# Index-weight columns as stationary operand of plain fp32 products, in a two-block kernel on eight cores

## Chip, cores and metric

One Trainium2 chip, eight cores, one program launched on all of them. The metric is the device time of the slowest core in microseconds; the time before is the median of three runs, 2118.48 us (2071.76 to 2203.22). Each core works the whole first block redundantly for all 256 tokens and then its own 32 tokens of the second block.

## The reference, cut to what matters

Two transformer blocks follow each other. The first has two layers over x (256 tokens, 2048 wide). In each layer

```python
u = rms_norm(h, norm_g[i])
z = u @ w_in[i]
(c_q, c_kv, k_rope, g_a, q_b, k_b, v_b, q_idx, k_idx, w_idx, g_b,
 q_c, k_c, v_c, g_c) = split_cols(z, IN_SPLITS)
...
rel = relu(einsum('bqhd,bkd->bqhk', qib, ki))
score = einsum('bqhk,bqh->bqk', rel, wb)      # wb: the eight w_idx columns
top_val, top_idx = lax.top_k(score, n_sel)
```

The eight columns `w_idx` of z (one per index head) weigh the index scores that choose 64 keys for each query. z is 7176 wide: fourteen chunks of 512 columns, and these eight. The second block (retention, mLSTM, product-key experts) is not touched.

## The kernel before, in words

All matrix weights of the layers come from HBM as a stream of pieces of 1 MB: a chunk of 512 output columns for four k blocks of 128 rows (`PIECE_KT` = 4); four pieces make a chunk. A ring of four SBUF buffers takes them in a fixed order (`RING`), SyncE issuing each load when the buffer's last user has counted up `piece_used` (L803). Pieces of w_ada for the second block are mixed into the ring at fixed slots (`ADA_SLOTS`: in slots 1, 2, 3, 5, 7, 8, 10, 11 ...); those are summed by VectorE (`ada_sum`, L300 and L302) or by TensorE.

Large products are done in split form: every fp32 operand is a high part rounded to fp32r and a low part, and `product` (L253 to L257) issues three matmuls: high x high, high x low, low x high. For each piece ScalarE rounds the high part (`split`, L1674, two halves) and VectorE subtracts it (L2149, two halves); TensorE waits for each half (`piece_low`).

A layer is a list of slots (`LAYER_PIECES`), one piece each: 56 of w_in, then w_out, then the gate. Slots 0 to 7 are pieces 0, 1, 2 of chunk 0, pieces 0, 1, 2 of chunk 1, piece 3 of chunk 0, piece 3 of chunk 1. The text calls slot q's weights piece q. In each slot every engine does its part of the stream and then a `side` step written by hand for that slot: turns, attention, evacuations. VectorE splits piece q and then runs `side(q)` and the ada sum of slot q; TensorE multiplies piece q and then runs `side(q)`, so VectorE is ahead of TensorE. In `side`, slot `evac_at(0)` = 8 evacuates chunk 0, slot 11 inverts the rms sums for the query and key columns (L2162, L2163), slot 12 applies them and TensorE turns those columns.

The tokens are the stationary operand: for k block k and token half s, `tile_pair` gives 128 x 128 of x, high (in `h_r`) and low (in `act_r`), and 512 weight columns move. In the slots of chunk 0 (0, 1, 2, 6) each k block is followed by the same with the eight index-weight columns moving, for both halves (`products`, L1233 to L1238): six matmuls of 8 columns behind six of 512. Their own split (`tail_high`, `tail_low`) is made by ScalarE (L1924 for layer 0, L1892 for layer 1) and VectorE (L2571, L2522). The result stands in PSUM bank 6 (tokens x 8, two halves) and VectorE scales it with the rms factor into z in slot 8 (L2384). Slot 26 uses it.

The second block has products of another form that the prediction uses: `gate_rows` (L1279 to L1288) takes 16 gate columns as stationary operand in plain fp32, k blocks side by side in four strips of 32 array columns (`tile_position`), 256 tokens moving; `sum_gates` (L1290) adds the four strips with a selecting matrix.

Of the kernel before, what the change touches and what calls it, by code (L numbers as in the profile page):

```python
# [7 lines left out]
F32 = mybir.dt.float32  # L8
# [3 lines left out]
ALU = mybir.AluOpType  # L12
# [4 lines left out]
P = 128  # L17
D = 2048
TOK = 256
OWN = TOK // N_CORES  # L20
GROUPS = P // OWN
NT = TOK // P
KT = D // P
PIECE_KT = 4
CHUNK = 512
PIECE = PIECE_KT * CHUNK
PIECES = 4
# [125 lines left out]
def build_program(nc, t):  # L153
    ctx = ExitStack()
    with ctx:
# [3 lines left out]
        def sem(name):  # L159
            return ctx.enter_context(nc.semaphore(name))  # L160
# [241 lines left out]
        W_TAIL = 2496  # L402
        tail_high = zt_r[:, 0, W_TAIL:W_TAIL + P].rearrange("p (k n) -> p k n", k=KT)
        tail_low = zt_r[:, 1, W_TAIL:W_TAIL + P].rearrange("p (k n) -> p k n", k=KT)

# [293 lines left out]
        tail_made = sem("tail_made")  # L699
        x_square = sem("x_square")  # L700
        wi_full = sem("wi_full")
        wi_read = sem("wi_read")
        a_square = sem("a_square")
# [234 lines left out]
        def _(pe):  # L938
# [3 lines left out]
            for n, (name, l) in enumerate(STAGES):  # L942
                begin(pe, n, () if name in FLOWING or name == "peer" else ALL)
                if name == "layers":
# [177 lines left out]
                    def side(l, q):  # L1122
                        if q == 12:
                            pe.wait_ge(a_normed, l + 1)
                            pe.wait_ge(wi_read, l + 1)
# [76 lines left out]

                    def products(l, q, blocks):
# [4 lines left out]
                        if blocks[0] == 0:  # L1208
# [8 lines left out]
                            if q == 0:  # L1217
                                pe.wait_ge(tail_made, 2 * (l + 1))
                                if l:
                                    pe.wait_ge(em_read, 8 * l)  # L1220
                        elif c == 0:
                            pe.wait_ge(tile_low, TILES(l, "mixed", 7))
                        for kk in blocks:
# [9 lines left out]
                            if name_ == "in" and c == 0:  # L1233
                                for s in range(NT):
                                    mm = product(pe, ps[:, 6, s * IDX_HEADS:(s + 1) * IDX_HEADS], tile_pair(l, name_, k, s),
                                                 (tail_high[:, k, :], tail_low[:, k, :]), k == 0 and s == 0, k == KT - 1 and s == 1)
                                if k == KT - 1:
                                    mm.then_inc(wi_full, 1)  # L1238
# [426 lines left out]
        def _(sc):  # L1665
            for n, (name, l) in enumerate(STAGES):
                begin(sc, n, () if name in FLOWING else ALL)
                if name == "layers":
# [134 lines left out]
                    def side(l, q):  # L1803
# [87 lines left out]
                        if q == 85 and l + 1 < DEPTH:  # L1891
                            sc.copy(tail_high, wtail[:, l + 1]).then_inc(tail_made, 1)  # L1892
# [31 lines left out]
                    sc.copy(tail_high, wtail[:, 0]).then_inc(tail_made, 1)  # L1924
# [210 lines left out]
        def _(dve):  # L2135

            for n, (name, l) in enumerate(STAGES):
# [5 lines left out]
                elif name == "layers":  # L2143
# [231 lines left out]
                    def side(l, q):  # L2375
# [4 lines left out]
                        elif q == evac_at(0):  # L2380
                            keep_z(l, 0)
                            dve.wait_ge(wi_full, l + 1)
                            for s in range(NT):
                                a = dve.tensor_scalar(zt[:, s, WI0:WI0 + IDX_HEADS], ps[:, 6, s * IDX_HEADS:(s + 1) * IDX_HEADS], x_inv[:, s:s + 1], None, ALU.mult)  # L2384
                            a.then_inc(wi_read, 1)
# [717 lines left out]
```

## Time and profile before

| | us |
|---|---|
| runs: lowest, median, highest | 2071.76, 2118.48, 2203.22 |
| profiled execution, span of its slowest core (core 2); the page gives no other time of it | 2092.9 |
| span of its fastest core (core 4) | 2043.5 |
| PE busy, of the span | 1796.7 (86%) |
| DVE busy | 1135.0 (54%) |
| ACT busy | 696.5 (33%) |
| HBM read over the span | 246 GB/s |

A span runs from the first to the last instruction of a core. PE is TensorE, DVE VectorE, ACT ScalarE, SP SyncE. A row of a timeline is start, length, engine, line, operation, output <- inputs, and in brackets the engine's idle time ahead of it and what ended it. Lengths of matmuls overlap, since they are pipelined: the distance between two starts is what one costs. The granted clock is the share of TensorE's full 2.4 GHz.

### The profile page before, as it was taken

What the parts mean: (1) busy time and instruction counts of PE and PEld (TensorE: products, weight loads), DVE (VectorE), ACT (ScalarE), POOL (GpSimd) and SP (SyncE); (2) the same over time, 40 slices, a digit from 0 to 9 for tenths busy, and PEclk for the clock granted to TensorE, in tenths of its full rate; (3) what the DMA queues carried; (4) which work ended last, traced back from release to release, by engine and by line L of the source; (5) the groups of instructions that cost most, each with busy time, mean ns of one, the idle gap of its engine ahead of it and who ended that gap; (6) DMA issues with size and microseconds to landing.
All of it is one profiled execution on the core that took longest, in us unless ns stands there. A gap on an engine that the chain in (4) does not pass through costs nothing. (4 is left out here: it accounts for less than half of the span.)

```text
span 2092.9 us, 23241 instructions; the slowest of 8 cores (2043.5 to 2092.9 us)
## 1 busy us (share of the span) xinstructions
PE 1796.7 (86%) x9345; PEld 1296.0 (62%) x9345; DVE 1135.0 (54%) x2079; ACT 696.5 (33%) x1141; POOL 108.3 (5%) x132
## 2 busy tenths in 40 slices
PE   6999999999789998999999988999987966554544
PEld 5778777778667777777778767777863441131111
DVE  4565366667566757646658657785133430055333
ACT  4232434545334433244546333463031210011001
POOL 0000000000000000000000000001000000013321
PEclk8878889999899999999999999999997986665555
DMA  5863346767677687445776777753699999989998
GB/s 172 270 228 141 129 152 231 241 236 247 221 247 256 225 279 267 166 158 200 244 254 225 241 260 249 261 207 121 224 312 345 339 335 345 339 264 262 340 339 285
DMA packets 74810, 515.82 MB, mean 246 GB/s; under 512 B 8688, under 2 KB 9088, under 8 KB 14544
## 3 DMA queue, kind: packets, MB, share of 16 engines
q1 hardware_dynamic: 59696, 422.44, 58.0%
q0 software_dynamic: 15008, 91.91, 13.7%
q8 instruction: 74, 1.21, 0.2%
q14 instruction: 32, 0.26, 0.0%
HBM read 511.95 MB, written 2.36 MB: 246 GB/s over the span
## 5 line engine op out<-in xcount | busy, mean ns | idle before, releaser
L2149 DVE TENSOR_TENSOR ring_r<-ring,high_r 128x1024 fp32r<-128x1024 f32 x352 | 415.1, 1221 | 259.4 <-ACT high_r L1674 257.4
L1674 ACT CAST high_r<-ring 128x1024 fp32r<-128x1024 f32 x352 | 351.4, 1049 | 458.8 <-DMA ring<-in_stream_dram 458.3
L255 PE MATMUL ps<-high_r,h_r 128*128 128x512 f32 x1056 | 445.0, 421 | 26.7 <-DVE ring_r L2149 26.3
L256 PE MATMUL ps<-ring_r,h_r 128*128 128x512 f32 x1056 | 428.0, 405 | 0.0
L257 PE MATMUL ps<-high_r,act_r 128*128 128x512 f32 x1024 | 415.3, 406 | 0.0
L255 PEld LDWEIGHTS ps<-high_r,h_r 128*128 128x128 f32 x1056 | 208.7, 198 | 106.8 <-issue 40.0
L256 PEld LDWEIGHTS ps<-ring_r,h_r 128*128 128x128 f32 x1056 | 209.1, 198 | 40.8 <-issue 1.3
L257 PEld LDWEIGHTS ps<-high_r,act_r 128*128 128x128 f32 x1024 | 202.6, 198 | 43.9
L302 DVE SCALAR_TENSOR_TENSOR wsmall<-ring,cols,wsmall 128x512 f32<-128x512 f32 x240 | 180.3, 751 | 49.7 <-DMA ring<-in_stream_dram 42.7
L255 PE MATMUL ps<-high_r,z_r 128*128 128x512 f32 x320 | 133.9, 418 | 18.2 <-DVE ring_r L2149 18.0
L257 PE MATMUL ps<-high_r,z_r 128*128 128x512 f32 x352 | 139.9, 397 | 0.0
L1651 PE MATMUL ps<-high,act 128*32 128x512 f32 x248 | 57.4, 1012 | 94.0 <-DMA high<-in_up_dram,z 74.4
L2987 DVE CUSTOM_DVE_ANT_0 act<-ring,ps 128x1024 f32<-128x1024 f32 x62 | 73.3, 1219 | 113.3 <-DMA ring<-in_down_dram,z 113.2
L256 PE MATMUL ps<-ring_r,z_r 128*128 128x512 f32 x320 | 130.3, 407 | 0.0
L1340 PE MATMUL ps<-high,z 128*32 128x512 f32 x400 | 70.5, 774 | 29.8 <-DMA high<-in_stream_dram 29.8
L1340 PE MATMUL ps<-ring,z 128*32 128x512 f32 x400 | 69.2, 753 | 28.6 <-DMA ring<-in_stream_dram 25.7
L255 PEld LDWEIGHTS ps<-high_r,z_r 128*128 128x128 f32 x320 | 62.1, 194 | 36.7 <-issue 20.2
L1986 ACT COPY z<-ps 128x512 f32<-128x512 f32 x25 | 14.6, 584 | 210.4 <-PE ps L1340 210.4
L1651 PEld LDWEIGHTS ps<-high,act 128*32 128x32 f32 x248 | 7.0, 136 | 115.9 <-ACT act L2129 59.2
L257 PEld LDWEIGHTS ps<-high_r,z_r 128*128 128x128 f32 x352 | 68.2, 194 | 16.4
L256 PEld LDWEIGHTS ps<-ring_r,z_r 128*128 128x128 f32 x320 | 62.3, 195 | 14.3 <-issue 1.4
L2128 ACT ACTIVATE z<-z 128x1 f32<-128x1 f32 x32 | 9.4, 295 | 161.1 <-DVE z L2987 160.7
(509 smaller groups left out, 2383.2 us busy)
## 6 DMA issues: line engine op xcount, KB each, us to landing
ring<-in_stream_dram SPq DMA_DIRECT2D x340, 1024.0 KB, 6.8
high<-in_stream_dram SPq DMA_DIRECT2D x60, 1024.0 KB, 20.9
r<-in_w_ple_dram POOLq DMA_DIRECT2D x8, 512.0 KB, 7.6
act<-in_w_uq_dram POOLq DMA_DIRECT2D x6, 576.0 KB, 11.7
act<-in_w_ukv_dram POOLq DMA_DIRECT2D x4, 768.0 KB, 9.7
act<-in_x_dram SPq DMA_DIRECT2D x4, 512.0 KB, 11.9
act<-in_x_dram POOLq DMA_DIRECT2D x4, 512.0 KB, 8.3
first_layer<-act POOLq DMA_DIRECT2D x1, 2048.0 KB, 11.7
```

The lines of the kernel that those rows point to most:

```text
L255: pe.matmul(out, lhs[0], rhs[0], start=start, stop=False)
L256: pe.matmul(out, lhs[0], rhs[1], start=False, stop=False)
L257: return pe.matmul(out, lhs[1], rhs[0], start=False, stop=stop)
L302: s = dve.scalar_tensor_tensor(mod_rows, w, by, mod_rows, ALU.mult, ALU.add)
L1340: mm = pe.matmul(ps[32 * q:32 * q + 32, own_bank(c), :], tiles(k), buf(i)[:, q * CHUNK:(q + 1) * CHUNK], start=(j == 0), stop=(j == PIECES ...
L1651: mm = pe.matmul(ps[32 * g:32 * g + 32, 6, :], hid_cols[:, tok, :], buf(i)[:, g * CHUNK:(g + 1) * CHUNK], start=(tok == 0), stop=(tok == O ...
L1674: sc.copy(high[:, b, half], ring[:, b, half]).then_inc(piece_high[b], 1)
L1986: a = sc.copy(part(c), ps[:, own_bank(c), :])
L2128: chain(sc, "act", sc.activation(hidden[:, tok:tok + 1], dots[:, tok, 0:1], ACT.Gelu, bias=dots[:, tok, 1:2]))
L2149: dve.tensor_tensor(ring_r[:, b, half], ring[:, b, half], high[:, b, half], ALU.subtract).then_inc(piece_low[b], 1)
L2987: dve.tensor_tensor_reduce(junk[u % 2], buf(i)[:, e * 1024:(e + 1) * 1024], ps[:, 2 * (u % 3):2 * (u % 3) + 2, :].rearrange("p b n -> p (b ...
```

## The change

The eight columns become the stationary operand (128 x 8) in plain fp32 products, the 256 tokens move: for each piece of chunk 0 four k blocks go to four strips of the array, once with the high part of x and once with the low part, read as plain fp32. They are issued behind the piece's own products, not between its k blocks. The result is 8 heads x 256 tokens in four partial sums at partitions 0, 32, 64, 96 of bank 6. VectorE copies it to SBUF in slot 8; TensorE adds the strips and turns it to tokens x 8 with two products against `sel16` in slot 10 (`add_index_weights`); VectorE scales it in slot 11. The split of the eight columns goes. Semaphore `tail_made` goes; `wi_summed` and `wi_kept` are new. TensorE's turns of slot 12 and slot 26 wait for `wi_kept`.

```diff
@@ -399,9 +399,7 @@
         norm_c_sq = r2[:, 3072:4352].rearrange("p (t h d) -> p t h d", t=NT, h=C_HEADS)
         norm_c_in = zt[:, :, QC0:QC0 + C_HEADS * HD].rearrange("p t (h d) -> p t h d", h=C_HEADS)
         x_inv = st[:, 74:76]
-        W_TAIL = 2496
-        tail_high = zt_r[:, 0, W_TAIL:W_TAIL + P].rearrange("p (k n) -> p k n", k=KT)
-        tail_low = zt_r[:, 1, W_TAIL:W_TAIL + P].rearrange("p (k n) -> p k n", k=KT)
+        wi_parts = zt[:, 0, 5888:5888 + TOK]
 
         x_high_k, x_low_k = (lambda k: h_r[:, k * TOK:(k + 1) * TOK]), (lambda k: act_r[:, k * TOK:(k + 1) * TOK])
 
@@ -696,10 +694,11 @@
         x_loaded = [sem(f"x_loaded{e}") for e in range(4)]
         ple_loaded = sem("ple_loaded")
         h_spilled = sem("h_spilled")
-        tail_made = sem("tail_made")
         x_square = sem("x_square")
         wi_full = sem("wi_full")
         wi_read = sem("wi_read")
+        wi_summed = sem("wi_summed")
+        wi_kept = sem("wi_kept")
         a_square = sem("a_square")
         a_normed = sem("a_normed")
         hd_full = sem("hd_full")
@@ -1120,9 +1119,11 @@
                         mm.then_inc(em_full, 1)
 
                     def side(l, q):
-                        if q == 12:
+                        if q == 10:
+                            add_index_weights(l)
+                        elif q == 12:
                             pe.wait_ge(a_normed, l + 1)
-                            pe.wait_ge(wi_read, l + 1)
+                            pe.wait_ge(wi_kept, l + 1)
                             turn_blocks(4, [columns(CQ0), columns(CQ0 + P)]).then_inc(turn_full, 1)
                             turn_blocks(5, [columns(CQ0 + 2 * P), columns(CKV0)]).then_inc(turn_full, 1)
                             turn_blocks(6, [columns(CKV0 + P), (kd[:, 0, :], kd[:, 1, :])]).then_inc(turn_full, 1)
@@ -1200,6 +1201,26 @@
                             return [(q - 1, (2, 3)), (q, (2, 3))]
                         return [(q, range(PIECE_KT))]
 
+                    def index_weights(l, j):
+
+                        if l and j == 0:
+                            pe.wait_ge(em_read, 8 * l)
+                        for i, x_part in enumerate((x_high_k, x_low_k)):
+                            for g in range(4):
+                                k = PIECE_KT * j + g
+                                mm = pe.matmul(ps[32 * g:32 * g + IDX_HEADS, 6, 0:TOK], wtail[:, l, k, :], x_part(k).bitcast(F32),
+                                               start=(i == 0 and j == 0), stop=(i == 1 and j == PIECES - 1), tile_position=(0, 32 * g))
+                        if j == PIECES - 1:
+                            mm.then_inc(wi_full, 1)
+
+                    def add_index_weights(l):
+
+                        pe.wait_ge(wi_read, l + 1)
+                        for s in range(NT):
+                            mm = pe.matmul(ps[:, 6, TOK + s * IDX_HEADS:TOK + (s + 1) * IDX_HEADS], wi_parts[:, s * P:(s + 1) * P], sel16[:, 0:IDX_HEADS],
+                                           start=True, stop=True)
+                        mm.then_inc(wi_summed, 1)
+
                     def products(l, q, blocks):
 
                         name_, c, j = LAYER_PIECES[q]
@@ -1214,10 +1235,6 @@
                                 pe.wait_ge(tile_low, TILES(l, "h1", 2 * (j + 1)))
                             if j == 0 and (l or name_ != "in" or c >= 2):
                                 pe.wait_ge(evac[par], EVAC0[f"{name_}{l}"] + c // 2 * 2)
-                            if q == 0:
-                                pe.wait_ge(tail_made, 2 * (l + 1))
-                                if l:
-                                    pe.wait_ge(em_read, 8 * l)
                         elif c == 0:
                             pe.wait_ge(tile_low, TILES(l, "mixed", 7))
                         for kk in blocks:
@@ -1230,12 +1247,8 @@
                                              k == 0, k == (11 if name_ == "out" and c < 2 else KT - 1))
                             if kk == PIECE_KT - 1:
                                 mm.then_inc(piece_used[b], 1)
-                            if name_ == "in" and c == 0:
-                                for s in range(NT):
-                                    mm = product(pe, ps[:, 6, s * IDX_HEADS:(s + 1) * IDX_HEADS], tile_pair(l, name_, k, s),
-                                                 (tail_high[:, k, :], tail_low[:, k, :]), k == 0 and s == 0, k == KT - 1 and s == 1)
-                                if k == KT - 1:
-                                    mm.then_inc(wi_full, 1)
+                        if name_ == "in" and c == 0:
+                            index_weights(l, j)
 
                     for e in range(4):
                         pe.wait_ge(x_loaded[e], 16)
@@ -1888,8 +1901,6 @@
                             e = (q - GATE_SLOT - 5) // 4
                             if e < (4 if l + 1 < DEPTH else 3):
                                 sigmoid_gate(l, e)
-                        if q == 85 and l + 1 < DEPTH:
-                            sc.copy(tail_high, wtail[:, l + 1]).then_inc(tail_made, 1)
                         if q >= 80 and q % 4 == 0 and q < 96:
                             e = (q - 80) // 4
                             if l + 1 < DEPTH:
@@ -1921,7 +1932,6 @@
                     sc.activation(st[:, 64:68], st[:, 68:72], ACT.Exp).then_inc(lam_exp, 1)
                     for e in range(4):
                         round_x(0, e, (2 * e, 2 * e + 1))
-                    sc.copy(tail_high, wtail[:, 0]).then_inc(tail_made, 1)
                     for q in range(3):
                         split(0, q)
                     for e in range(4):
@@ -2380,14 +2390,17 @@
                         elif q == evac_at(0):
                             keep_z(l, 0)
                             dve.wait_ge(wi_full, l + 1)
-                            for s in range(NT):
-                                a = dve.tensor_scalar(zt[:, s, WI0:WI0 + IDX_HEADS], ps[:, 6, s * IDX_HEADS:(s + 1) * IDX_HEADS], x_inv[:, s:s + 1], None, ALU.mult)
-                            a.then_inc(wi_read, 1)
+                            dve.tensor_copy(wi_parts, ps[:, 6, 0:TOK]).then_inc(wi_read, 1)
                         elif q - 2 in IN_LAST:
                             keep_z(l, IN_LAST.index(q - 2))
                         if q == 10:
                             rope_key(l)
                         elif q == 11:
+                            dve.wait_ge(wi_summed, l + 1)
+                            for s in range(NT):
+                                a = dve.tensor_scalar(zt[:, s, WI0:WI0 + IDX_HEADS], ps[:, 6, TOK + s * IDX_HEADS:TOK + (s + 1) * IDX_HEADS],
+                                                      x_inv[:, s:s + 1], None, ALU.mult)
+                            a.then_inc(wi_kept, 1)
                             dve.wait_ge(a_square, l + 1)
                             inverse(rs[:, 40:44], rs[:, 8:12])
                         elif q == 12:
@@ -2423,7 +2436,7 @@
                         for m, i in heads_at(q, 6):
                             at_finish(l, m, i)
                         if q == 26:
-                            dve.wait_ge(wi_read, l + 1)
+                            dve.wait_ge(wi_kept, l + 1)
                             add_index(l, 0, range(IDX_HEADS))
                         elif q in (29, 30):
                             add_index(l, 1, range(4 * (q - 29), 4 * (q - 29) + 4))
@@ -2517,9 +2530,6 @@
                                     a.then_inc(a_normed, 1)
                             elif q - 2 in C_TURN_AT:
                                 split_ctx(C_TURN_AT.index(q - 2))
-                        if q == 85 and l + 1 < DEPTH:
-                            dve.wait_ge(tail_made, 2 * l + 3)
-                            dve.tensor_tensor(tail_low, wtail[:, l + 1], tail_high, ALU.subtract).then_inc(tail_made, 1)
                         if l + 1 < DEPTH and q >= 80 and q % 4 == 0 and q < 96:
                             split_x(l + 1, (q - 80) // 4, (4, 5))
                         for a0, slots in enumerate(ADA_SLOTS):
@@ -2567,8 +2577,6 @@
                     dve.wait_ge(consts, 16 * 3)
                     for e in range(4):
                         split_x(0, e, (2 * e, 2 * e + 1))
-                    dve.wait_ge(tail_made, 1)
-                    dve.tensor_tensor(tail_low, wtail[:, 0], tail_high, ALU.subtract).then_inc(tail_made, 1)
                     for q in range(3):
                         split(0, q)
                     dve.wait_ge(lam_exp, 1)
```

## Rows read from the trace of the kernel before

**Rows 1.** Cores: span and granted clock of cores 2 and 4.
```profile
core 2: 2092.9 us, clock 0.873
...
core 4: 2043.5 us, clock 0.898
```

**Rows 2.** Windows of core 2: busy, counts, granted clock, DMA share, GB/s.
```profile
24.00:43.00 19.00, 18.79 (x59) 15.92 (x59) 9.13 (x15) 9.67 (x20) 0.70 (x1) 0.50 0.39 129
...
58.00:81.00 23.00, 20.41 (x78) 16.44 (x79) 14.71 (x20) 8.57 (x10) 0.69 (x2) 0.88 0.93 283
...
757.00:787.00 30.00, 26.50 (x133) 21.74 (x133) 19.61 (x25) 13.86 (x20) 1.96 (x4) 1.00 0.95 317
24.00:786.00 762.00, 732.36 (x3258) 581.77 (x3259) 458.49 (x773) 297.94 (x455) 11.61 (x18) 0.90 0.64 219
```

**Rows 3.** Waits of PE, 24 to 786 us: total us, times, longest.
```profile
PE ps L255 <- DVE ring_r L2149: 32.7, 15, 7.3
```

**Rows 4.** Timeline of PE, piece 0 of layer 0: start, length, instruction.
```profile
24.21 0.77 PE L255 MATMUL ps<-high_r,h_r 128*128 128x512 f32 x1 [3.93 <-DVE ring_r L2149]
...
28.04 0.77 PE L255 MATMUL ps<-high_r,h_r 128*128 128x512 f32 x1
...
31.88 0.77 PE L255 MATMUL ps<-high_r,h_r 128*128 128x512 f32 x1
```

**Rows 5.** Timeline of PE, later: blocks with and without the index products.
```profile
47.45 0.48 PE L255 MATMUL ps<-high_r,h_r 128*128 128x512 f32 x1
...
49.51 0.48 PE L255 MATMUL ps<-high_r,h_r 128*128 128x512 f32 x1
...
59.04 0.39 PE L255 MATMUL ps<-high_r,h_r 128*128 128x512 f32 x1
...
60.40 0.39 PE L255 MATMUL ps<-high_r,h_r 128*128 128x512 f32 x1
```

**Rows 6.** Timeline of PE, the gate rows of the second block.
```profile
1444.44 0.65 PE L1286 MATMUL ps<-h_r,wsmall 128*16 128x256 f32 x8
...
1450.93 0.65 PE L1287 MATMUL ps<-act_r,wsmall 128*16 128x256 f32 x8
1451.50 0.50 PE L255 MATMUL ps<-high_r,h_r 128*128 128x512 f32 x1
```

**Rows 7.** Groups of PE: plain fp32 products of 256 columns, all 128 rows out.
```profile
L981 PE MATMUL ps<-z,act 128*128 128x256 f32 x120 | 29.7, 408 | 0.0
```

**Rows 8.** Windows of core 0, then core 4, 43 to 48 us, columns as in 2.
```profile
43.00:48.00 5.00, 5.00 (x16) 4.13 (x16) 2.75 (x4) 0.00 (x0) 0.00 (x0) 0.50 0.05 21
...
43.00:48.00 5.00, 5.00 (x29) 4.30 (x29) 1.22 (x2) 0.00 (x0) 0.00 (x0) 1.00 0.29 64
```

**Rows 9.** Timeline of PE, layer 1: clock low, then full.
```profile
1211.91 0.77 PE L255 MATMUL ps<-high_r,z_r 128*128 128x512 f32 x1 [5.64 <-DVE ring_r L2149]
...
1217.16 0.52 PE L255 MATMUL ps<-high_r,z_r 128*128 128x512 f32 x1
```

**Rows 10.** Timeline of PE: products that waited for their split, layers 0 and 1.
```profile
58.24 0.50 PE L255 MATMUL ps<-high_r,h_r 128*128 128x512 f32 x1 [0.38 <-DVE ring_r L2149]
...
66.31 0.50 PE L255 MATMUL ps<-high_r,h_r 128*128 128x512 f32 x1 [2.35 <-DVE ring_r L2149]
...
759.11 0.47 PE L255 MATMUL ps<-high_r,h_r 128*128 128x512 f32 x1 [0.91 <-DVE ring_r L2149]
...
778.58 0.47 PE L255 MATMUL ps<-high_r,h_r 128*128 128x512 f32 x1 [2.19 <-DVE ring_r L2149]
```

**Rows 11.** Groups: the sum of gate parts, the index evacuation, a 256-column copy.
```profile
L1293 PE MATMUL ps<-sel,wsmall 128*128 128x16 f32 x8 | 1.0, 252 | 0.0
...
L2384 DVE TENSOR_SCALAR z<-ps,st 128x8 f32<-128x8 f32 x4 | 0.7, 218 | 0.0
...
L2406 DVE COPY z<-ps 128x256 f32<-128x256 f32 x2 | 0.8, 416 | 0.0
```

**Rows 12.** DVE: the ada sum of slot 11 in layer 0, then the group of splits.
```profile
121.37 3.12 DVE L302 SCALAR_TENSOR_TENSOR wsmall<-ring,cols,wsmall 128x512 f32<-128x512 f32 x4 [1.56 <-DMA ring<-in_stream_dram]
...
L2149 DVE TENSOR_TENSOR ring_r<-ring,high_r 128x1024 fp32r<-128x1024 f32 x352 | 415.1, 1221 | 259.4 <-ACT high_r L1674 257.4
```

## Prediction

> **What bounds the kernel now.** I read the cores first, then the windows by stage, then the waits of PE, then its timeline where the index products stand. The cores show which one sets the time: core 2, at 2092.9 us; core 4 is done after 2043.5 [rows 1]. The windows show that in layer 0 PE works 732.36 of 762 us, so that PE is the bound of a layer as a whole; but between 58 and 81 us, and again between 757 and 787, the DMA share is 0.93 and 0.95 [rows 2], so that right behind the index products the weight stream is nearly full as well. The waits show what little PE loses: 32.7 us in 15 waits, all for the low half of a weight piece (line 2149) [rows 3]. That wait is a loop: a buffer is free when PE has used its piece, then the new piece is loaded, split by ACT and DVE, and used. So time that PE saves shifts the loop too, and is kept until the stream can't go faster.
>
> **What goes.** In layer 0 the first piece is worked at the low clock (0.50 of full, 1.2 GHz, over 24 to 43 us [rows 2]): its blocks start at 24.21, 28.04 and 31.88, 3.84 us each [rows 4]. At full clock (2.4 GHz) a block with index products takes 49.51 - 47.45 = 2.06 us, and six products of 512 columns alone take 60.40 - 59.04 = 1.36 us [rows 5], 0.227 each. So the six products of eight columns and the slower restart behind them cost 0.70 us a block at full clock. Sixteen blocks a layer: 11.2 us a layer at full clock, more at the low one.
>
> **What comes.** Eight plain fp32 products a piece, 256 columns moving, four strips of 32 array columns side by side. The gate rows of the second block have this form, with 16 stationary columns: 64 calls (two records a call) from 1444.44 to 1451.50 [rows 6], 7.06 us, 0.110 us each. A piece then costs 8 x 0.110 = 0.88 us, a layer 3.5 us. The gate rows take both parts of one strip in a row and the new loop goes round the strips first, so I don't expect it to be dearer. The bound on the other side is a product that overlaps with none: the 60 calls (120 records) of 256 columns with all 128 rows out take 29.7 us, 0.495 us each [rows 7], 4.0 us a piece.
>
> The Trainium skill (TensorE: Matmul & The Clock Gate, "Measured speedup vs the span model") puts packing four strips at 3.07 times for row tiles and three column strips at 2.38 times, less than their number. By it a product would cost an estimated 0.495 / 3.07 = 0.161 us and the gain would be 64 x 0.051 = 3.3 us smaller. The gate rows at 0.110 speak for fuller overlap, so this rule stays out of my sum.
>
> **The clock.** The low stretch at the start lasts until 43 us on core 2; on core 0 the clock is still 0.50 between 43 and 48, on core 4 it is 1.00 there [rows 8]. Where PE starts low in plain 512-column products, as at 1211.91 after a wait of 5.64, twelve products bring it to full clock: it is at 1217.16 the first time shorter [rows 9], 5.25 us. Before the rise PE did nothing there but products of 512 columns; at the start it did products of 512 and of eight columns in turn. With the eight-column ones gone I take 5.25 us low from 24.21 on, 0.4375 a product. If it stays low as long as before, I lose what that gives (priced below).
>
> **The sum, layer 0.** Before: piece 1 is freed in its last block (47.45 + 1.43 = 48.88), piece 2 in the fourth block after 49.51 (49.51 + 3 x 2.06 + 1.43 = 57.1); PE waits 0.38 until 58.24 for piece 3 and 2.35 until 66.31 for piece 4 [rows 10]. So the loop from free to use is 9.4 and 9.2 us. After: piece 0 takes 5.25 + 12 x 0.227 = 7.97, done at 32.2; index 0.88; piece 1 5.45, free at 38.5; index; piece 2 free at 44.8; index, PE ready at 45.7 instead of 57.86, 12.1 earlier. Piece 3 is tied to the loop: 38.5 + 9.4 = 47.9, 10.4 earlier, with a new wait of 2.2 us. Piece 4: 44.8 + 9.2 = 54.0, 12.3 earlier. The DMA share of 0.93 behind that says that not all of it is kept: between 10.4 and 12.3 I take 11. The fourth index piece (slot 6) gives 4 x 0.70 - 0.88 = 1.9 more.
>
> **The sum, layer 1.** The clock is full there. Piece 0 is free 3 x 0.70 = 2.1 us earlier, piece 1 7 x 0.70 - 0.88 = 4.0, and PE is ready for piece 3 12 x 0.70 - 3 x 0.88 = 5.8 earlier. Piece 3, which came 0.91 us late at 759.11, follows piece 1: 4.0. The stream is at 0.95 from 757 on, and PE waits 2.19 at 778.58 [rows 10]; if the stream gains only what its start does it is 2.1. I take 3.0 there, and 1.9 for the fourth piece.
>
> **Smaller parts.** The two new sums of index parts (add_index_weights) are of the form of the gate sums, 4 calls in 1.0 us [rows 11]: 0.25 each, 0.5 a layer, on PE's path. On DVE a copy of 256 columns (0.42) replaces two evacuations (2 x 0.22) [rows 11] and those two come again in slot 11. There DVE now waits for PE's slot 10, with the inverse, the ada sum (3.12) and the split of piece 12 (first half 1.22 [rows 12]) queued behind it. From the end of PE's slot 10 that is 0.5 + 0.44 + 3.12 + 1.22 = 5.3 and the inverse, against 0.5 + 5.45 that PE still has before it needs the split: covered, by half a microsecond; uncovered it costs a wait of that size. PE's own wait for the copy is on DVE's slot 8, two pieces back. The split of the tail (ACT and DVE, once a layer) goes; in layer 0 it stands ahead of the first ring split, I take 0.2 us.
>
> Sum: layer 0 11 + 1.9 - 0.5 + 0.2 = 12.6, layer 1 3.0 + 1.9 - 0.5 = 4.4: 17 us. The span of core 2 goes from 2092.9 to 2076. The runs shown are 2071.76, 2118.48 and 2203.22, so that execution lies between the lowest and the median; I take the 17 us off the median: 2101.5 us. A difference of 2% (42 us) is about what a measurement of this kernel can tell from none.
>
> **Rivals.**
> The clock stays low as long as before (chance 0.2). Speaks for it: the stretch's length varies from core to core as if something else set it. Then PE works until 43 us at the low clock: 24.21 + 24 x 0.4375 = 34.7, index at twice its price 1.76, about 15 products by 43, the last 9 at 0.227: piece 1 free at 45.1 instead of 48.88, piece 2 at 51.4 instead of 57.1. Layer 0 gives 3.8 to 5.7, less DMA, 5 + 1.9 - 0.3; with layer 1 11 us: 2107.5.
>
> The stream takes the gain (0.2). For it: 0.93 and 0.95 right behind, and cold spells of PE may follow the new waits. Against it: the DMA engines stand at a share of 0.39 between 24 and 43 us [rows 2]. Then only the earlier start of the stream counts: piece 0 was free at 24.21 + 3 x 3.84 + 6 x 0.4375 = 38.4 and is free at 32.2, 6.2 us, less 2.6 for a new spell (half of 5.25) in layer 0; 2.1 in layer 1; less 1.0 for the sums of parts: 4.7 us, 2113.8.
>
> The strips don't overlap (0.05), and the kernel is slower. A product then costs 0.495 [rows 7]: 64 x (0.495 - 0.110) = 24.6 us against 17, 7.6 slower: 2126. It turns from a gain into a loss above 0.110 + 17 / 64 = 0.38 us a product. The gate rows, in the same form, speak against it. It would also be the case in which the change does not do what it says.
>
> Chance of the forecast: 0.55.
>
> **How the numbers follow.** The gain reaches from 4.7 to 22 us (22 when the stream keeps all of 12.3 and 5.8 and the fourth pieces give 1.9 each), 2096.5 to 2113.8. The runs themselves spread by more: the lowest lies 47 below the median, so the range reaches down to 2071.76 - 20 = 2052, and up to the slower rival, 2126. All cases lie within 2% (42 us); I leave 0.04 for faster and 0.02 for slower.
>
> **What would show it.** PE's first product of piece 3 near 48 instead of 58.24; the granted clock at 1.00 by 31 us on every core; eight products of a piece in 0.9 us; a wait of about 2 us for the third piece in both layers; layer 1 shorter by 4 to 5 us between its first product and slot 12. A block of index products above 1.5 us a piece, or a clock of 0.50 past 35 us, would make the sum wrong; so would a wait of PE or DVE at slots 10 to 12 that was not there.

## The result, and the profile after

The changed kernel takes 2061.4 us against 2073.72 us for the kernel before (medians of twenty runs each): ratio 0.9941 [0.9919, 0.9963], 12.3 us less (7.7 to 16.8). The forecast was 17 us less, called no change that a measurement could tell. The measurement tells it. Two of the three runs behind the 2118.48 of before were disturbed ones, so the level of the forecast was 45 us too high; the gain is what can be judged.

The cores of the profile after, first the one that the prediction followed, then the fastest (of before: [rows 1]):

```profile
core 2: 2059.1 us, clock 0.896
...
core 4: 2035.1 us, clock 0.899
```

Windows of core 2 (busy time and count of PE, weight loads, DVE, ACT, POOL; granted clock; DMA share; GB/s), to be held against [rows 2]; the start now lies at 27.00 instead of 24.21:

```profile
27.00:50.00 23.00, 22.67 (x120) 16.18 (x120) 12.26 (x19) 11.16 (x22) 1.26 (x2) 0.88 0.55 186
50.00:73.00 23.00, 17.45 (x65) 13.90 (x66) 15.43 (x19) 7.97 (x9) 0.53 (x1) 0.85 0.77 252
714.00:750.00 36.00, 30.43 (x139) 24.00 (x137) 20.07 (x27) 12.59 (x19) 2.15 (x4) 0.91 0.96 327
```

PE's clock at the start is 0.88 instead of 0.50. But in layer 1 (714 to 750) PE stands idle for 5.6 of 36 us and the clock is 0.91, with the DMA engines at 0.96.

PE's timeline, core 2, the opening of layer 0 (start, length, instruction, and in brackets the wait ahead of it):

```profile
27.00 0.77 PE L255 MATMUL ps<-high_r,h_r 128*128 128x512 f32 x1 [4.86 <-DVE ring_r L2159]
...
41.93 0.62 PE L1211 MATMUL ps<-h_r,wsmall 128*8 128x256 f32 x8
42.37 0.62 PE L1211 MATMUL ps<-act_r,wsmall 128*8 128x256 f32 x8
42.91 0.51 PE L255 MATMUL ps<-high_r,h_r 128*128 128x512 f32 x1
...
50.94 0.50 PE L255 MATMUL ps<-high_r,h_r 128*128 128x512 f32 x1 [1.27 <-DVE ring_r L2159]
...
61.28 0.80 PE L255 MATMUL ps<-high_r,h_r 128*128 128x512 f32 x1 [4.61 <-DVE ring_r L2159]
```

The eight products (sixteen records) of a piece take 0.98 us from 41.93 to the next block; four strips take 0.44 (41.93 to 42.37). Piece 3 (at 50.94) starts 23.9 us after the layer's first product (34.0 before: 58.24 - 24.21), piece 4 (at 61.28) 34.3 (42.1 before). The length of 0.80 at 61.28 instead of 0.50 is a product at the low clock: the granted clock fell to 0.50 at 59.9 us, during the wait of 4.61 ahead of it, and stayed there until 66.7.

The same in layer 1, which starts at 691.75 on this core (732.53 before). Piece 4 and piece 8, after, and both of them before:

```profile
723.79 0.80 PE L255 MATMUL ps<-high_r,h_r 128*128 128x512 f32 x1 [5.57 <-DVE ring_r L2159]
...
753.92 0.79 PE L255 MATMUL ps<-high_r,h_r 128*128 128x512 f32 x1 [3.58 <-DVE z L2187]
```

```profile
765.21 0.50 PE L255 MATMUL ps<-high_r,h_r 128*128 128x512 f32 x1 [0.40 <-DVE ring_r L2149]
...
793.82 0.50 PE L255 MATMUL ps<-high_r,h_r 128*128 128x512 f32 x1 [0.39 <-DVE z L2177]
```

Two waits of 0.4 us have become 5.57 and 3.58, with a low clock behind both. Piece 4 starts 32.0 us into the layer; before it started 32.7 us into it.

To compare kernels I take two stages from the timelines of all eight cores: from PE's first 512-column product of a layer to its first turn of slot 12, median over the cores, and beside it PE's waits in the stage. They hold all that the change touches but the scaling's reader in slot 26 and the split of the eight columns, which is gone (ahead of layer 0 and in slot 85).

| kernel (one profile each) | layer 0 (waits) | layer 1 (waits) | time, ratio to before |
|---|---|---|---|
| before | 106.3 (7.7) | 97.9 (9.1) | |
| before, again (r9) | 106.1 (9.4) | 96.4 (8.4) | 0.9985 [0.9947, 1.0024] |
| after | 96.9 (11.1) | 97.6 (12.4) | 0.9941 [0.9919, 0.9963] |
| after, again (r5) | 96.0 (11.8) | 97.2 (12.3) | 0.9993 [0.9955, 1.0032] |

So the whole gain lies in layer 0: 9.4 us (10.1 in the second pair), and layer 1 gains 0.3 (-0.8). Two profiles of one kernel differ by up to 1.5 us in a stage. In the first profile of before two cores (2 and 3) stood at a granted clock of 0.81 for 53 us of layer 0's stage; the other six have a median of 105.3, which would make the 9.4 an 8.4.

In layer 1 the change spares PE 6.8 us of work (16 blocks at 0.70, less 3.9 for the new products and 0.5 for the sums). This came back as 3 to 4 us more of waits and as low clock: it stood at 0.50 for 17.1 us of that stage, against 6.8 before (13.7 against 5.1 in the second pair, median core). Half of the 9 to 10 us more at half the clock is work lost, so by estimate the two together take some 8 us.

### The profile page after: what moved, and what is told of

It reads as the page before. It is cut to its first block, busy times and chain, and to the rows that moved or that the text cites. A ratio compares the mean times of both kernels' runs of the same rounds, so it can differ in the third digit from the quotient of the medians.

```text
span 2059.1 us, 23126 instructions; the slowest of 8 cores (2035.1 to 2059.1 us)
## 1 busy us (share of the span) xinstructions
PE 1748.6 (85%) x9289; PEld 1246.6 (61%) x9289; DVE 1135.9 (55%) x2079; ACT 696.0 (34%) x1139; POOL 108.3 (5%) x132
## 4 chain that ended last, share of the span: by engine, by line
PE 65%; DMA 26%; DVE 5%; ACT 2%; issue 1%; SPq 0%; POOL 0%; POOLq 0%; ACTq 0%; DVEq 0%
PE ps L255 16%; PE ps L256 15%; PE ps L257 15%; DMA ring<-in_stream_dram 9%; DMA high<-in_stream_dram 9%; DMA high<-in_up_dram,z 8%; PE ps L1353 2%; DVE ring_r L2159 2%; PE ps L1497 1%; PE ps L287 1%; PE ps L980 1%; ACT high_r L1687 1%; PE ps L1118 1%; PE ps L1373 1%; PE ps L1054 1%
## 5 line engine op out<-in xcount | busy, mean ns | idle before, releaser
L255 PE MATMUL ps<-high_r,h_r 128*128 128x512 f32 x1056 | 433.6, 411 | 36.8 <-DVE ring_r L2159 31.8
L256 PE MATMUL ps<-ring_r,h_r 128*128 128x512 f32 x1056 | 419.0, 397 | 0.0
L257 PE MATMUL ps<-high_r,act_r 128*128 128x512 f32 x1024 | 406.4, 397 | 0.0
L255 PEld LDWEIGHTS ps<-high_r,h_r 128*128 128x128 f32 x1056 | 202.5, 192 | 118.2 <-issue 36.4
L256 PEld LDWEIGHTS ps<-ring_r,h_r 128*128 128x128 f32 x1056 | 202.8, 192 | 41.1 <-issue 0.7
L257 PEld LDWEIGHTS ps<-high_r,act_r 128*128 128x128 f32 x1024 | 196.0, 191 | 43.1
L1664 PE MATMUL ps<-high,act 128*32 128x512 f32 x248 | 54.9, 970 | 96.9 <-DMA high<-in_up_dram,z 96.9
L1996 ACT COPY z<-ps 128x512 f32<-128x512 f32 x25 | 14.6, 584 | 207.6 <-PE ps L1353 207.6
## 6 DMA issues: line engine op xcount, KB each, us to landing
act<-in_w_ukv_dram POOLq DMA_DIRECT2D x4, 768.0 KB, 10.3
```

Of the source, the lines that this page charges most:

```text
L255: pe.matmul(out, lhs[0], rhs[0], start=start, stop=False)
L256: pe.matmul(out, lhs[0], rhs[1], start=False, stop=False)
L257: return pe.matmul(out, lhs[1], rhs[0], start=False, stop=stop)
L1664: mm = pe.matmul(ps[32 * g:32 * g + 32, 6, :], hid_cols[:, tok, :], buf(i)[:, g * CHUNK:(g + 1) * CHUNK], start=(tok == 0), stop=(tok == O ...
```

## The experiments

Two theories are tested. For layer 0: the eight-column products between the blocks kept the clock at half, so that their kind costs more than their time. For layer 1: the weight stream, and beside it the 2 MB write of h for the second layer, set the opening, so that what PE saves becomes waits.

**The index products left out** (e1_no_index), the change otherwise whole:

```diff
                             for g in range(4):
+                                if (j, i, g) not in ((0, 0, 0), (PIECES - 1, 1, 0)):
+                                    continue
                                 k = PIECE_KT * j + g
```

> The changed kernel with the eight index products of a piece left out (two of the 32 of a layer stay; the index weights are wrong, the rest of the work is there). Read from PE's first 512-column product of a layer to its turn in slot 12, median of the eight cores: layer 0 took 106.3 us before and 96.9 after, layer 1 97.9 and 97.6. Theory S, that the weight stream sets the time of the opening of layer 1: leaving out another 3.3 us of PE's work does not shorten it, layer 1 stays at 96 to 98, and PE's waits there grow from 12.4 to 14 to 16 us. Rival P, that PE's work counts and something else of the change (the sums of parts, VectorE's wait in slot 11) costs the gain: layer 1 comes to 94 or less. Layer 0 94 to 96 by S, 93.5 by P.

Layer 0 93.4 (waits 11.1), layer 1 97.0 (12.1); its six runs (median 2087.11 against 2061.56, lowest 2056.68) gave no ratio. In layer 0 the new products still cost 2.6 to 3.5 us, as the rival had it there. In layer 1 even taking nearly all of them away gains nothing, as the theory of the stream says. The median wait there did not grow to 14 to 16 us, but four cores (2 to 5) stood at a granted clock of 0.81 for 51 to 63 us of that stage. On the four others the stage takes 97.7 with waits of 14.7, as expected. Windows of core 0, one of these, the same stretch of layer 1 in before, after and this kernel:

```profile
709.00:745.00 36.00, 34.46 (x177) 28.74 (x176) 24.00 (x31) 16.86 (x23) 2.15 (x4) 1.00 0.96 317
```

```profile
705.00:741.00 36.00, 31.13 (x143) 24.60 (x144) 22.44 (x29) 14.59 (x21) 2.15 (x4) 0.95 0.98 305
```

```profile
709.00:745.00 36.00, 32.18 (x130) 24.95 (x130) 21.78 (x29) 12.46 (x19) 2.15 (x4) 0.92 0.97 316
```

On this core the stream's rate (317, 305, 316 GB/s) and the DMA share (0.96, 0.98, 0.97) hardly differ, while the clock falls from 1.00 to 0.95 and 0.92. It is not so on all: over the eight cores the share in this stretch is 0.79 to 0.98 after the change, so that a full stream alone doesn't explain the waits.

**The old products, grouped behind the piece** (e2_before_grouped): the kernel before with its six eight-column products of each k block moved out of the loop; no product is saved.

```diff
-                            if name_ == "in" and c == 0:
+                        if name_ == "in" and c == 0:
+                            for kk in blocks:
+                                k = PIECE_KT * j + kk
```

> The kernel before with its split products of eight columns moved behind the piece's own products (24 in a row), nothing else changed, so no work is saved. Theory C, that the eight-column products between the blocks kept the clock low at the start: the clock is at 1.00 by 34 us on most cores as in the changed kernel, and layer 0 takes 98 to 101 us in place of 106.3; layer 1 stays at 98; ratio to before 0.996 to 0.998. Rival W, that all of the gain of layer 0 is saved work: the clock stays at 0.50 until 34 to 50 us, layer 0 stays at 105 to 107, ratio 1.000.

Layer 0 101.7 (8.2), layer 1 100.2 (7.7), ratio 1.0004 [0.9973, 1.0035], not the 0.996 to 0.998 expected. The first low stretch lasted 14 to 27 us in before, 3 to 27 in its second profile, 3 to 10 after the change (two profiles), and here 3 to 7 on the seven cores that show one. So layer 0 gained 4.4 to 4.6 of the 9.4 us without a product less: it is enough to take the products from between the blocks. But layer 1 lost 2.3 to 3.8, which I had not expected. Windows and timeline of core 6, in layer 0, show why:

```profile
29.00:36.00 7.00, 7.00 (x44) 6.17 (x44) 5.12 (x11) 6.19 (x14) 0.00 (x0) 0.99 0.26 78
36.00:39.00 3.00, 3.00 (x9) 2.32 (x8) 1.25 (x3) 1.50 (x5) 0.63 (x1) 0.50 0.44 178
39.00:44.00 5.00, 5.00 (x33) 4.44 (x31) 2.20 (x3) 0.00 (x0) 0.07 (x1) 0.96 0.39 118
```

```profile
32.16 0.17 PE L255 MATMUL ps<-z_r,h_r 128*128 128x8 f32 x1
...
34.64 0.25 PE L257 MATMUL ps<-z_r,act_r 128*128 128x8 f32 x1
34.75 0.48 PE L255 MATMUL ps<-high_r,h_r 128*128 128x512 f32 x1
...
36.39 0.63 PE L255 MATMUL ps<-high_r,h_r 128*128 128x512 f32 x1
```

PE is busy without a gap (7.00 of 7.00, 3.00 of 3.00), yet behind 24 products of eight columns in a row (32.16 to 34.75) the clock falls to 0.50 for 3 us. In layer 1 the same core's clock dips behind each of the first three pieces, where before kept 1.00; each of the other cores has one to three such dips in the first 32 us. So the 4.4 to 4.6 us is a net value (on core 6 itself layer 0 took 107.4), and moving the old products is no substitute for replacing them.

**A thinner stream** (e3_after_thin and e4_before_thin): the eight w_ada pieces of a layer's first slots loaded at a quarter of their bytes, in the changed kernel and in the one before. VectorE's sums read that quarter four times (not shown here).

```diff
-                sp.dma_start(ring[:, b, :], t["stream"][c, j]).then_inc(piece_full[b], 16)
+                n = CHUNK if c in THIN_ADA else PIECE
+                sp.dma_start(ring[:, b, 0:n], t["stream"][c, j][:, 0:n]).then_inc(piece_full[b], 16)
```

> The changed kernel, where the first two groups of w_ada pieces of each layer (eight pieces, slots 1 to 11) load a quarter of their bytes, and VectorE's sums of them read that quarter four times (the modulation is wrong, the number and length of VectorE's instructions are the same): 6 MB less in the opening of each layer. Theory S: the waits go with the bytes, layer 1 takes 88 to 91 us in place of 97.6 and layer 0 89 to 93 in place of 96.9. Rival Z, that PE waits for VectorE's evacuation of chunk 0 and its sums in order, not for bytes: layer 1 stays at 95 or more.

> The kernel before with the same eight pieces a layer cut to a quarter of their bytes. With e3 it gives what the change is worth when the stream is not full. Theory S: layer 1 takes 93 to 96 us here, so that the change gives 4 to 6 us there in place of 0.3, and the ratio of e3 to e4 is 0.990 to 0.993, below the 0.9941 of the kernels themselves. Rival Z: the change still gives under 2 us in layer 1.

After: 91.7 (8.0) and 92.4 (10.3), ratio 1.0014 [0.997, 1.0058]. Before: 101.1 (7.4) and 94.7 (7.5), 0.9989 [0.9949, 1.003]. Fewer bytes shorten layer 1 by 5.2 us after the change but by 3.2 before it (1.7 against its second profile), and the change is now worth 2.3 there instead of 0.3. The direction is that of the theory; the size is short of the 4 to 6 us expected, and waits of 10.3 remain. The whole times don't show it either: 0.990 to 0.993 was expected between the two. By estimate the 6 MB left out are some 20 us of a stream at 305 GB/s, and only 5 came back. Something else was still in the way.

**The write of h cut to a sixteenth** (r6_after_no_spill), one 2 MB transfer on POOL's queue (the second layer then reads x back in its place, the same number of bytes), with the kernel after once more beside it (r5_after_again):

```diff
-                            pool.dma_start(HRES.rearrange("(t p) d -> p t d", p=P), hx).then_inc(h_spilled, 16)
+                            pool.dma_start(HRES[:, 0:P].rearrange("(t p) d -> p t d", p=P), hx[:, :, 0:P]).then_inc(h_spilled, 16)
```

> The changed kernel itself, again, beside the kernel before on the chip that ran the first four experiments (there the kernel before stood at 2061.56 us, in the first comparison at 2073.72). Theory S and rivals alike: ratio 0.992 to 0.996; layer 0 96 to 98 us, layer 1 97 to 99, from PE's first product of the layer to the turn of slot 12. If it is 0.999 or more, the gain is not the same on all chips, and the readings by stage must carry the explanation.

> The changed kernel, where layer 0 writes a sixteenth of h back to HBM (128 KB in place of 2 MB) and layer 1 reads x in its place, so that the result is that of another residual. The write stands in the opening of layer 1, beside the weight stream. Theory S, refined: bytes of the write and of the w_ada pieces, not the number of steps, fill the stream there: the third piece's wait in layer 1 falls from 5 to 7 us to 3 or less, and layer 1 takes 92 to 95 us in place of 97.6; layer 0 stays at 96 to 98. Rival L, that the wait is the length of the loop from a freed buffer to a split piece: layer 1 stays at 96 or more.

The write's row among the DMA issues (KB each, median us from issue to landing), first of before, then of after, both core 2 (over all cores 7.4 to 11.7, and 10.6 to 18.7):

```profile
first_layer<-act POOLq DMA_DIRECT2D x1, 2048.0 KB, 11.7
```

```profile
first_layer<-act POOLq DMA_DIRECT2D x1, 2048.0 KB, 16.4
```

It goes out 13.0 us into layer 1 on core 4 (692.53 against 679.52; 11.3 to 13.4 on the others), and lands later now. Before, piece 4's buffer came free 24.2 us into the layer on this core, when the write had landed; after, 19.0 us into it, beside the write. The load that SyncE issues then, on core 4 before, after and with the write cut:

```profile
ring<-in_stream_dram SPq DMA_DIRECT2D x1, 1024.0 KB, 5.8
```

```profile
ring<-in_stream_dram SPq DMA_DIRECT2D x1, 1024.0 KB, 12.9
```

```profile
ring<-in_stream_dram SPq DMA_DIRECT2D x1, 1024.0 KB, 6.3
```

With the write cut, layer 1 takes 90.5 (8.0) instead of 97.2 to 97.6, layer 0 95.3 (9.8); ratio 0.9916 [0.9892, 0.9939]. 7 us of layer 1 for one transfer: more than the 2 to 5 expected. PE's timelines of all eight cores say where (layer 1, median core, us):

| | from the end of piece 2's products to piece 4 | from the layer's first product to piece 4 |
|---|---|---|
| before | 8.8 | 32.8 |
| after | 15.0 | 33.8 |
| after, stream thinned (e3) | 14.6 | 33.4 |
| after, write cut (r6) | 8.9 | 27.8 |

So it is the write and not the bytes of the w_ada pieces that holds piece 4; the w_ada pieces count later in the stage.

The kernel after ran again at 0.9993 [0.9955, 1.0032], outside the 0.992 to 0.996 expected, though its stages repeat to within 0.9 us. It ran on another chip than the first four experiments. The seven runs behind this ratio reach from 2046.7 to 2074.6 us, those of before beside them from 2056.6 to 2073.9, so that a gain of 12 us can't be told there.

**Both taken away** (r7_after_thin_no_spill, r8_before_thin_no_spill): the edits of the last two together, after and before.

> Both cuts in the changed kernel: a quarter of the bytes of eight w_ada pieces a layer, and a sixteenth of the write of h. Theory S: layer 1 takes 87 to 90 us (92.4 with the first cut alone), PE's waits there fall from 10.3 to 5 to 7; layer 0 as with the first cut alone, 90 to 93. Rival L: layer 1 stays at 91 or more and the waits at 9 or more.

> Both cuts in the kernel before. Theory S: layer 1 takes 92 to 94 us (94.7 with the first cut alone), so that the change is worth 4 to 5 us of layer 1 when the stream has room, against 0.3 in the full kernels and 2.3 with the first cut. Rival L: 2.3 or less again.

After: 92.4 (7.8) and 86.1 (5.3), ratio 0.9865 [0.9835, 0.9894]. Before: 98.1 (6.5) and 94.5 (6.6), 0.9958 [0.9944, 0.9972]. The changed kernel's layer 1 falls by 11.5 us, that of before by only 3.4 (1.9 against its second profile), and the change is worth 8.4 in layer 1. The whole times say the same: beside the same runs of before the two intervals do not meet. PE's saved work was there all along; it is the write, and behind it the stream, that took it. The 8.4 is more than the 4 to 5 expected. Piece 4 starts 5.4 us earlier (26.8 instead of 32.2 into the layer), and the fourth index piece and the sums make that 6.8 by the count of products; the other 1.6 is no more than two profiles of one kernel differ by.

**The kernel before, again** (r9_before_again), and **the write in four quarters** (r10_spill_quarters), a complete kernel: each quarter of h goes out as soon as its gate is done.

```diff
-                            pool.wait_ge(gate_used, 4 * (l + 1))
-                            pool.dma_start(HRES.rearrange("(t p) d -> p t d", p=P), hx).then_inc(h_spilled, 16)
+                            for e in range(4):
+                                cs = slice(e * CHUNK, (e + 1) * CHUNK)
+                                pool.wait_ge(gate_used, 4 * l + e + 1)
+                                pool.dma_start(HRES[:, cs].rearrange("(t p) d -> p t d", p=P), hx[:, :, cs]).then_inc(h_spilled, 16)
```

> The kernel before, profiled a second time, on a chip where the kernel before has been run beside the experiments. If layer 0 of the kernel before depends on how long the clock stays low at its start, it takes 101 to 107 us here and differs from core to core with the length of the low stretch (13 to 28 us in the first profile); layer 1 is 97 to 99. Rival: layer 0 is at 96 to 98 here, as in the changed kernel, and the change gives nothing in it on this chip. Ratio 1.000.

> The changed kernel, whose write of h to HBM is cut into four, each issued when its quarter of h is done, in place of one write of 2 MB behind the last; the result is the reference's. Theory S: three quarters of the write leave the opening of layer 1, which takes 92 to 95 us in place of 97.4 (90.5 where nearly all of the write was left out); ratio to the kernel before 0.990 to 0.995. Rival: the earlier writes hold up the stream of the last slots of layer 0 by as much, the time stays.

The same kernel against itself gives 0.9985 [0.9947, 1.0024]: about 0.4% is what such a comparison can't tell apart. Its layer 0 goes with the first low stretch: on core 1 that lasted 3 us, and layer 0 took 95.5 us there, no more than after the change. The four profiles of kernels with eight-column products between the blocks (before, r9, e4, r8) hold 32 cores: the stretch lasts over 13 us on 22 of them, 10 on two and 3 to 7 on eight. On the 72 cores of the nine profiles with wide products (after, r5, e1, e3, r6, r7, r10 to r12) it is never above 10.3.

The quarters, POOL's timeline of core 4:

```profile
602.85 0.73 POOL L886 DMA_DIRECT2D first_layer<-act  x1 [6.30 <-DVE act L2376]
635.11 0.71 POOL L886 DMA_DIRECT2D first_layer<-act  x1 [31.53 <-DVE act L2376]
660.24 0.72 POOL L886 DMA_DIRECT2D first_layer<-act  x1 [24.43 <-DVE act L2376]
686.88 0.71 POOL L886 DMA_DIRECT2D first_layer<-act  x1 [25.91 <-DVE act L2376]
```

Three of four are out before the opening of layer 1, which starts at 675.49 here. It takes 92.6 (7.8), layer 0 95.1 (10.5); ratio 0.9949 [0.9917, 0.998], as expected. From piece 2 to piece 4 it is 10.5 us instead of 15.0. In its comparison it was faster than before; the change alone was clear of 1 in one of two. Its 5 us in layer 1 is the firm part, the difference of the whole times between the two is inside their intervals.

**Evacuation of slot 8 ahead of DVE's split** (r11_side_first), for the rival that the waits for the evacuation (line 2187) cost layer 1 its gain:

```diff
-        SIDE_FIRST = range(14, 78)
+        SIDE_FIRST = (8, *range(14, 78))
```

> The changed kernel with the evacuation of chunk 0 in slot 8 ahead of the split of piece 8, on ScalarE and VectorE (it stood behind). In the changed kernel PE waits 1.3 to 3.6 us for that evacuation at slot 8 of each layer. Theory S: the piece comes late from the stream, so that the wait changes its name from the evacuation to the split and at most 1 us a layer goes: layer 1 96.5 to 98. Rival Z, that the order of the steps holds PE: 2 us or more a layer go, layer 1 95 or less.

Layer 0 95.1 (11.1), layer 1 99.2 (12.4), 1.0034 [0.9989, 1.0078]: 1.6 to 2.0 us longer in layer 1, outside the range expected and on the wrong side for the rival (98.9 on the four cores that kept clear of a clock of 0.81). That order is not the cause.

**The new products in the old place** (r12_interleaved): two of them, high and low of one strip, behind each k block.

```diff
-                        if name_ == "in" and c == 0:
-                            index_weights(l, j)
+                            if name_ == "in" and c == 0:
+                                index_weights(l, j, kk)
```

> The changed kernel with its fp32 index products issued two behind each k block, not eight behind the piece. If the place between the blocks kept the clock low in the kernel before, it does so here: low until 34 to 50 us, layer 0 101 or more. If the kind of product did (eight columns moving), the clock is full by 34 us as in the changed kernel: layer 0 95 to 98.

The clock rose after 3 to 7 us on all cores, as after the change. So the long low stretch takes both, products of eight moving columns and their place between the blocks: wide products in that place (here) end it, and so does another place for the old ones (e2). But layer 0 took 104.9 (7.3) instead of 95 to 98 and layer 1 101.5 (6.5), 1.0025 [0.9993, 1.0058]. PE's timeline, core 6:

```profile
29.97 0.60 PE L1210 MATMUL ps<-h_r,wsmall 128*8 128x256 f32 x2
30.41 0.59 PE L1210 MATMUL ps<-act_r,wsmall 128*8 128x256 f32 x2
30.93 0.50 PE L255 MATMUL ps<-high_r,h_r 128*128 128x512 f32 x1
```

Two products of one strip take 0.96 us (29.97 to 30.93), as long as eight in four strips (0.98). Sixteen blocks pay 15.4 us a layer here, four pieces 3.9 after the change. It is not that two products of a strip follow each other: `gate_rows` issues both parts of a strip in a row (L1286, L1287) and pays 0.110 a product [rows 6]. Here no products of other strips stand beside them to overlap with.

## Why the prediction missed, point by point

- **The clock of layer 0: right.** "5.25 us low from 24.21 on": the clock rose 5.5 us after the first product on core 2 (at 32.5, not by 31, as that product came at 27.00) and 2.8 to 6.1 after it on the eight. The rival of a clock that stays low is out. What this gives depends on how long the clock would have stayed low without the change, which differs by 24 us between profiles and cores.
- **The price of a product: right.** 0.110 forecast, 0.44 us for four strips measured, that is 0.11; a piece 0.98 instead of 0.88, with the restart. The strips overlap; with one strip at a time, r12, a product costs 0.44 to 0.52, about the rival's 0.495 [rows 7]. The Trainium skill (TensorE: Matmul & The Clock Gate, "Measured speedup vs the span model") gives four packed row strips 3.07 times; here, in column strips of 256 moving columns, one strip's product and four strips' products both take 0.44, four times, so the measurement decides for full overlap.
- **The smaller parts: right.** The two sums of a layer were put at 0.5 us, and their four records (two a call, about 0.26 each, overlapping) take 0.51 together; DVE's wait in slot 11 was covered: its scaling follows the split with no wait ahead of it.

The group of the sums (ns lowest, median, highest, and where they stand), then DVE's timeline in slot 11, both of after, core 2:

```profile
L1220 PE MATMUL ps<-sel,z x8: 170/256/256, 109.6 to 773.3; 128*128 128x8 f32 x8
```

```profile
108.44 2.36 DVE L2159 TENSOR_TENSOR ring_r<-ring,high_r 128x1024 fp32r<-128x1024 f32 x2 [2.23 <-ACT high_r L1687]
110.72 0.35 DVE L2401 TENSOR_SCALAR z<-ps,st 128x8 f32<-128x8 f32 x2
```

- **Layer 0: the mechanism right, the term too large.** Forecast 12.6, measured 9.4 and 10.1. Piece 3 came 10.1 us earlier (forecast 10.4), its wait was 1.27 (2.2). Piece 4 came 7.8 us earlier, not the 11 taken, behind a wait of 4.61 and a new low stretch. The failing step is "Between 10.4 and 12.3 I take 11": the loop from free to use is kept by piece 3 (8.8 us on the median core, 8.9 before) and not by piece 4 (12.9 instead of 8.7). With the stream thinned that loop is 10.8; two loads of other weights on POOL's queue (w_uq, 15.3 and 22.0 us in, on core 2) stand beside it as well, and their part was not tested. On core 2 the whole stage took 12.7 us less, 98.0 instead of 110.6, close to the 12.6 forecast: that is luck, as this core was one of the two at a clock of 0.81 before.
- **Layer 1: the step that failed.** "I take 3.0 there, and 1.9 for the fourth piece": measured 0.3 and -0.8 instead of 4.4. The prediction saw the stream at 0.95 and still let the piece follow its buffer at the old distance: that distance grew from 8.8 to 15.0 us for piece 4. It did not name the write of h, which stands in the same opening; without it the distance is 8.9. With both taken away the gain is there, 8.4 us. For this layer the rival that the stream takes the gain, down to the cold spells behind the new waits, was right, and even its 2.1 us was too much.
- **Whether the change could be told.** "A difference of 2% (42 us) is about what a measurement of this kernel can tell from none" fails: twenty runs a side gave an interval of 0.2% either way, and 0.6% is clear of it. The spread of the three runs shown was taken for the resolution.
- **Readings that were off.** The window from 24 to 786 us is not layer 0 alone: on core 2 of before layer 1 starts at 732.53. The wait of 2.19 at 778.58 is that of piece 6; piece 4 waited 0.40. The upper end of 22 us leaves out the 0.8 of the smaller parts. None of these enters the sum of 17.

The size of the whole gain stays open. The first comparison gives 0.9919 to 0.9963, the second 0.9955 to 1.0032; they meet only at 0.9955 to 0.9963 (8 to 9 us), which is no interval of its own, and the stages of the two pairs of profiles give 9.7 and 9.3 us for a median core. The time is that of the slowest of eight cores, whose spans after differ by 24 us (2035.1 to 2059.1), and e3 shows that shorter stages (20 us in all against before) need not show in it: its median core spans 2043.6 us, against 2058.9 and 2053.0 in the two profiles of before, but its slowest, at the lowest clock of the eight (0.873), spans 2054.6.

## What to carry to other kernels

Ask of a saved stretch of TensorE's work not only what it is worth at that clock, but what else stands in the transfers of that stage, small queues included: here one 2 MB write took 7 us of a stage, as much as the change could give there, because the time saved moved a load from behind the write to beside it. Eight-column products cost their time and the clock besides; as the stationary operand of a few wide products, side by side in strips, they cost little and leave the clock alone. Let the products of several strips stand together: two products of one strip alone between blocks cost as much as eight in four strips.

## What the runs showed of the hardware

The clock can stay at half, or fall to half, on an engine that is never idle. Products of eight columns in turn with blocks of 512 kept it at 0.50 for 14 to 27 us from the start (before), though on one core of its second profile for 3 us only (r9). They left it at 1.00 in the opening of layer 1 on seven of eight cores, where it was high already; 24 of them in a row took it from 0.99 to 0.50 for 3 us (e2); wide products in the same place did neither (r12). And a wait of 4.6 or 5.6 us of PE costs more than itself: the products behind it start at the low clock (0.80 us long instead of 0.50).

A 1 MB load issued beside a 2 MB write took 12.9 us to land, and 5.8 to 6.3 without one (core 4, layer 1).
